# The meta keys' values of a pair of heads as one 96-row product of rounded parts

## The diff under test

The meta keys' rows become three rounded parts in one float32r product of 96 rows, which comes first in pv and covers both heads (128 output channels). Of the probabilities the rows 0 to 31 and 64 to 95 hold the rounded value and the rows 32 to 63 the rest after rounding; of the values the rows 0 to 63 hold the rounded value and the rows 64 to 95 the rest. To get them, the p_meta tile is written three times beside itself by GpSimd (96 columns), turned by TensorE as before, copied to pt_meta with rounding by ScalarE (meta_probs), and VectorE replaces the middle 32 rows by the difference (meta_probs_rest), in place of its copy of 32 rows but after score_lo and part_lo. The values' parts are made once a layer, by ScalarE and GpSimd. The meta queries' code moves its rows from 32 to 96, the staging copy writes six copies instead of two, and the memsets of the filled-up rows go. The scratch space for dynamic transfers becomes 1024 bytes instead of 8192.

```diff
@@ constants and buffers
-VS = SEQ + 3 * META
+PARTS = 3 * MV
+VS = SEQ + PARTS + META
...
-        PT = sb("PT", [P, 1024 + 512])
+        PT = sb("PT", [P, 1024 + 3 * P])
...
-        p_meta = sb("p_meta", [P, 2, 2, MV])
+        p_meta = sb("p_meta", [P, 2, 2, PARTS])
+        pt_meta = sb("pt_meta", [P, SEQ], F32R)
+        v_meta = sb("v_meta", [P, 6 * P], F32R)
@@ ScalarE
+                    if t == V_META_AT:
+                        act.wait_ge(aux_free, l * LAYER_A + (B1_AUX + V_IN_LAYER + 1))
+                        act.activation(v_meta[0:PARTS, :], v_tok[0:PARTS, 2, :], ACT.Copy).then_inc(v_meta_made, 1)
...
+                def meta_probs(p):
+
+                    act.wait_ge(turned1_out, l * PAIRS + p + 1)
+                    act.activation(pt_meta[0:PARTS, :], PS[0:PARTS, 7, 0:SEQ], ACT.Copy).then_inc(probsT_act, 1)
...
                     for j in (2 * s, 2 * s + 1):
                         split_hi(cb + (c + j + AHEAD), (sl + c + j + AHEAD) % RING)
+                        if j == 2 * s and s > 0:
+                            meta_probs(s - 1)
...
                 for s in range(BRANCH_C):
                     if s == 1:
+                        meta_probs(PAIRS - 1)
                         pair_hi(act, l, PAIRS - 1)
@@ TensorE
-                            mm = pe.transpose(PS[0:3 * META, b, 2 * P:3 * P], vs[:, 2 * P:VS], ident)
+                            mm = pe.transpose(PS[0:PARTS + META, b, 2 * P:3 * P], vs[:, 2 * P:VS], ident)
...
                     for qt in range(2):
-                        mm = pe.transpose(PS[0:MV, 7, qt * P:(qt + 1) * P], p_meta[:, p % 2, qt, :], ident)
+                        mm = pe.transpose(PS[0:PARTS, 7, qt * P:(qt + 1) * P], p_meta[:, p % 2, qt, :], ident)
                     mm.then_inc(turned1_out, 1)
 
                 def pv(p):
 
                     typ, t, _, _ = pair_tiles(p)
                     pe.wait_ge(probsT_dve, l * (2 * PAIRS) + 2 * p + 2)
+                    if p == 0:
+                        pe.wait_ge(v_meta_made, 2 * l + 2)
+                    vc = v_column(typ, t, 0)
+                    pe.matmul(PS[:, 7, 0:SEQ], v_meta[0:PARTS, vc:vc + P], pt_meta[0:PARTS, :], start=True, stop=False,
+                              skip_group_check=True)
                     for kt in range(2):
                         for b in range(2):
                             vc = v_column(typ, t, b)
-                            pe.matmul(PS[64 * b:64 * b + 64, 7, 0:SEQ], v_tok[:, kt, vc:vc + 64],
-                                      PT_b[b][:, kt * SEQ:(kt + 1) * SEQ], start=(kt == 0), stop=False)
-                    for b in range(2):
-                        vc = v_column(typ, t, b)
-                        mm = pe.matmul(PS[64 * b:64 * b + 64, 7, 0:SEQ], v_tok[:, 2, vc:vc + 64], PT2[:, 0:SEQ],
-                                       start=False, stop=True)
+                            mm = pe.matmul(PS[64 * b:64 * b + 64, 7, 0:SEQ], v_tok[:, kt, vc:vc + 64],
+                                           PT_b[b][:, kt * SEQ:(kt + 1) * SEQ], start=False, stop=(kt == 1), skip_group_check=True)
                     mm.then_inc(pv_out, 1)
@@ VectorE
-                step(dve.memset(v_tok[MV:2 * MV, 2, :], 0.0))
...
-                if q == 2 and u in (6, 7):
-                    r = MV if u == 6 else 2 * MV
-                    step(dve.memset(PT2[r:2 * r, 0:SEQ], 0.0))
-                if q == 2 and u == 9:
-                    step(dve.memset(v_tok[2 * MV:4 * MV, 2, :], 0.0))
...
                     dve.wait_ge(turned1_out, l * PAIRS + p + 1)
                     dve.tensor_copy(PT_b[1], PS[:, 6, 0:512]).then_inc(probsT_dve, 1)
-                    dve.tensor_copy(PT2[0:MV, 0:SEQ], PS[0:MV, 7, 0:SEQ]).then_inc(probsT_dve, 1)
+
+                def meta_probs_rest(p):
+
+                    dve.wait_ge(probsT_act, l * (2 * PAIRS) + 2 * p + 2)
+                    dve.tensor_tensor(pt_meta[MV:2 * MV, :], PS[MV:2 * MV, 7, 0:SEQ], pt_meta[MV:2 * MV, :].bitcast(F32),
+                                      ALU.subtract).then_inc(probsT_dve, 1)
...
                     if s < PAIRS - 1:
                         score_lo(s + 1)
                     part_lo(2 * s)
+                    meta_probs_rest(s - 1)
                     gate_out(2 * s + 1)
...
                         turned1(PAIRS - 1)
+                        meta_probs_rest(PAIRS - 1)
@@ GpSimd
                 for k in range(5):
                     turn_tile(k)
+                pool.wait_ge(roped, l * ROPES + 5)
+                pool.wait_ge(v_meta_made, 2 * l + 1)
+                pool.tensor_tensor(v_meta[2 * MV:PARTS, :], v_tok[2 * MV:PARTS, 2, :], v_meta[2 * MV:PARTS, :].bitcast(F32),
+                                   ALU.subtract).then_inc(v_meta_made, 1)
+                pool.wait_ge(v_meta_made, 2 * l + 2)
...
-                        pool.tensor_tensor(p_meta[:, s % 2, :, META * b:META * b + META], S4[:, s % 2, b, :, SEQ:L],
-                                           denp[:, i:i + 2].unsqueeze(2).to_broadcast([P, 2, META]), ALU.mult)
+                        parts = p_meta[:, s % 2, :, :].rearrange("p q (r k) -> p q r k", k=MV)
+                        pool.tensor_tensor(parts[:, :, :, META * b:META * b + META],
+                                           S4[:, s % 2, b, :, SEQ:L].unsqueeze(2).to_broadcast([P, 2, PARTS // MV, META]),
+                                           denp[:, i:i + 2].unsqueeze(2).unsqueeze(3).to_broadcast([P, 2, PARTS // MV, META]), ALU.mult)
```

More of the change, by code:

```diff
@@ L93 @@
 ROPE_AT = {10: [0], 11: [1], 13: [2], 14: [3], 16: [4]}
-SQRT_AT, ROOT_AT, HIGH_AT = 12, 15, 18
+SQRT_AT, ROOT_AT, HIGH_AT, V_META_AT = 12, 15, 18, 22
 QKV_EVENTS = {0: [("stat", 0)], 9: [("sumC", 0)], 19: [("castC", 0), ("castC", 1)]}
@@ L102 @@
 LAYER_A = 2 + AUX_QKV
+V_IN_LAYER = 1 + QKV_EVENT_LIST.index(("v", 5))
 CASTC_IN_LAYER = 1 + QKV_EVENT_LIST.index(("castC", 0))
@@ L263, in build @@
         PT_b = [PT[:, 0:512], PT[:, 512:1024]]
-        PT2 = PT[:, 1024:1536]
         PTm, PTm2 = Gf[:, 22 * L:22 * L + 256], Gf[:, 22 * L + 256:22 * L + 384]
@@ L369, in build @@
         router_w_ready = sem("router_w_ready")
-        dve_step, act_step, pool_step = sem("dve_step"), sem("act_step"), sem("pool_step")
+        dve_step, pool_step, v_meta_made = sem("dve_step"), sem("pool_step"), sem("v_meta_made")
         lam_products, lam_exp, exp1_done, logits1_ready = (
@@ L1057, in m_turned @@
                     if m == 1:
-                        act.activation(PTm[MV:MV + META, 0:192], PS[0:META, 6, 0:192], ACT.Copy).then_inc(m_probsT, 2)
+                        act.activation(PTm[PARTS:PARTS + META, 0:192], PS[0:META, 6, 0:192], ACT.Copy).then_inc(m_probsT, 2)
                         return
                     act.activation(PTm, PS[:, 6, 0:256], ACT.Copy).then_inc(m_probsT, 1)
-                    act.activation(PTm2[MV:MV + META, :], PS[0:META, 6, 256:384], ACT.Copy).then_inc(m_probsT, 1)
+                    act.activation(PTm2[PARTS:PARTS + META, :], PS[0:META, 6, 256:384], ACT.Copy).then_inc(m_probsT, 1)
                 def load_bias(p):
@@ L1786, in turn1 @@
                     pe.wait_ge(probs_ready, l * 24 + 2 * p + 2)
-                    pe.wait_ge(probsT_act, l * PAIRS + p + 1)
+                    pe.wait_ge(probsT_act, l * (2 * PAIRS) + 2 * p + 1)
                     for kt in range(2):
@@ L1845, in m_pv @@
                                 vc = v_column(1, t, b)
-                                mm = pe.matmul(PS[64 * b:64 * b + 64, 6, META * t:META * t + META], v_tok[MV:MV + META, 2, vc:vc + 64],
-                                               PTm[MV:MV + META, 48 * t + 32 * b:48 * t + 32 * b + META], start=True, stop=True)
+                                mm = pe.matmul(PS[64 * b:64 * b + 64, 6, META * t:META * t + META], v_tok[PARTS:PARTS + META, 2, vc:vc + 64],
+                                               PTm[PARTS:PARTS + META, 48 * t + 32 * b:48 * t + 32 * b + META], start=True, stop=True)
                     else:
@@ L1850, in m_pv @@
                             for b in range(2):
-                                vc, r = v_column(m, 0, b), slice(0, P) if kt < 2 else slice(MV, MV + META)
+                                vc, r = v_column(m, 0, b), slice(0, P) if kt < 2 else slice(PARTS, PARTS + META)
                                 probs = PTm[:, kt * P + 64 * b:kt * P + 64 * b + 64] if kt < 2 else PTm2[r, 64 * b:64 * b + 64]
@@ L2544, in _ @@
                         step(dve.tensor_tensor(dst, ps, rstd[:, 0:n], ALU.mult))
-                        dve.tensor_copy(vstage[i % 2][:, L:VS].rearrange("p (r k) -> p r k", r=2),
-                                        dst[:, SEQ:L].unsqueeze(1).to_broadcast([P, 2, META])).then_inc(out_free, 1)
+                        dve.tensor_copy(vstage[i % 2][:, L:VS].rearrange("p (r k) -> p r k", k=META),
+                                        dst[:, SEQ:L].unsqueeze(1).to_broadcast([P, PARTS // META, META])).then_inc(out_free, 1)
                     else:
```

(13 more changed lines are left out.)

## The computation

```python
# of each of the three attention branches, per head (64 channels)
p = softmax(concat([s_meta, s_win]))          # one branch has a sink logit in the denominator too
o = (einsum('bnhgqm,bmhd->bnqhgd', p[..., :META], vm)      # 16 meta keys
     + einsum('bnhgqk,bnkhd->bnqhgd', p[..., META:], vb))  # the tokens of the window
# of the mixer
up = einsum('blnc,ncd->blnd', branches, w_branch)
g = sigmoid(gates)                            # 3 * 1024 columns of n @ w_in
out = sum(g * up, axis=2) @ w_out
```

## Where the time went without the edit

| | before |
|---|---|
| median of 3 runs | 1626.86 us (1626.74 to 1627.43) |
| the profiled execution | 1627.5 us, span 1625.7 us |
| granted TensorE clock, mean | 0.998 |
| PE busy | 1613.0 us (99%) |
| DVE busy | 1185.9 us (73%) |
| ACT busy | 910.8 us (56%) |
| POOL busy | 315.6 us (19%) |
| chain that ended last, PE's share | 97% |
| 612 to 720 us (attention of the first layer): PE, DVE, ACT, POOL busy | 107.83, 84.90, 63.39, 49.58 us of 108 |
| 1270 to 1360 us (of the second): PE, DVE, ACT, POOL busy | 89.99, 70.88, 54.39, 50.96 us of 90 |
| weight load of a turn: 128x128 of the tokens, 128x32 of p_meta | 140 ns, 97 ns |
| mean of one p_meta product on POOL (128x32), 612 to 700 us | 502 ns |

### Profiler output for the unedited kernel

How to read it: one execution, slowest core, us unless ns; L and a number is a source line. 1 busy time by engine, 2 the same in 40 slices (tenths; PEclk the granted TensorE clock), 3 DMA queues, 4 the chain that set the end, 5 groups by cost and what they waited for, 6 DMA issues and landing times.

```text
span 1625.7 us, 33790 instructions
## 1 busy us (share of the span) xinstructions
PE 1613.0 (99%) x12606; PEld 1535.6 (94%) x12606; DVE 1185.9 (73%) x2000; ACT 910.8 (56%) x1501; POOL 315.6 (19%) x347
## 2 busy tenths in 40 slices
PE   9999999999999999999999999999999999999998
PEld 8898888899999998989999999999999898999998
DVE  7678888886655787868866657665568786887754
ACT  5567888854444566555544444444456665554543
POOL 1031222210002116424300010000103653520001
PEclk9999999999999999999999999999999999999999
DMA  8455999845555543435555555555545343565554
GB/s 290 141 186 190 334 349 368 297 151 173 175 173 177 163 154 119 142 109 165 189 174 175 173 170 181 171 177 171 179 159 176 120 156 120 180 196 189 183 184 139
DMA packets 88507, 301.59 MB, mean 186 GB/s; under 512 B 9553, under 2 KB 16721, under 8 KB 88017
## 3 DMA queue, kind: packets, MB, share of 16 engines
q1 hardware_dynamic: 84048, 295.93, 54.2%
q10 hardware_dynamic: 4352, 4.20, 0.9%
HBM read 298.74 MB, written 1.34 MB: 185 GB/s over the span
## 4 chain that ended last, share of the span: by engine, by line
PE 97%; DVE 1%; ACT 1%; DMA 0%; issue 0%; SPq 0%; DVEq 0%; ACTq 0%
PE PS L1160 25%; PE PS L1162 25%; PE PS L1161 25%; PE PS L1626 3%; PE PS L1625 3%; PE PS L1624 3%; PE PS L1806 1%; PE PS L1770 1%; PE PS L1780 1%; PE PS L1790 1%; PE PS L1810 1%; PE PS L1169 1%; PE PS L1570 0%; PE PS L1171 0%; PE PS L1170 0%; PE PS L1349 0%
## 5 line engine op out<-in xcount | busy, mean ns | idle before, releaser
L1969 DVE TENSOR_TENSOR w_lo<-raw,w_hi 128x1024 fp32r<-128x1024 f32 x486 | 611.2, 1262 | 200.1 <-ACT w_hi L614 139.7
L1160 PE MATMUL PS<-x_hi,w_hi 128*128 128x272 f32 (+1 forms) x2320 | 672.8, 290 | 3.0 <-DVE x_lo L1974 1.7
L1162 PE MATMUL PS<-x_hi,w_lo 128*128 128x272 f32 (+1 forms) x2320 | 662.8, 286 | 0.0
L1161 PE MATMUL PS<-x_lo,w_hi 128*128 128x272 f32 (+1 forms) x2320 | 660.9, 285 | 0.0
L1160 PEld LDWEIGHTS PS<-x_hi,w_hi 128*128 128x128 f32 x2320 | 437.0, 188 | 9.2 <-issue 4.5
L1161 PEld LDWEIGHTS PS<-x_lo,w_hi 128*128 128x128 f32 x2320 | 437.9, 189 | 0.3
L1162 PEld LDWEIGHTS PS<-x_hi,w_lo 128*128 128x128 f32 x2320 | 437.1, 188 | 0.0
L614 ACT ACTIVATE w_hi<-raw 128x1024 fp32r<-128x1024 f32 x326 | 339.9, 1054 | 140.5 <-PE PS L1162 124.7
L618 ACT ACTIVATE w_hi<-raw 128x1024 fp32r<-128x1024 f32 x160 | 169.8, 1061 | 224.1 <-PE PS L1162 224.1
L1160 PE MATMUL PS<-a_hi,w_hi 128*128 128x272 f32 (+1 forms) x1024 | 292.3, 285 | 0.0
L1162 PE MATMUL PS<-a_hi,w_lo 128*128 128x272 f32 (+1 forms) x1024 | 292.2, 285 | 0.0
(11 more groups left out here) (406 smaller groups left out, 1884.0 us busy)
## 6 DMA issues: line engine op xcount, KB each, us to landing
raw<-stream SPq DMA_DIRECT2D x486, 512.0 KB, 3.5
G<-stream SPq DMA_DIRECT2D x60, 512.0 KB, 5.4
biasB<-rpbz ACTq DMA_DIRECT2D x16, 256.0 KB, 3.8
G<-b1mats SPq DMA_DIRECT2D x2, 1024.0 KB, 7.3
raw<-stream SPq DMA_DIRECT2D x6, 256.0 KB, 6.0
h<-xT SPq DMA_DIRECT2D x4, 272.0 KB, 4.7
mat<-mats SPq DMA_DIRECT2D x1, 1080.0 KB, 5.0
out<-qk SPq DMA_DIRECT2D x3, 256.0 KB, 2.5
```

Source lines behind the costliest of these rows:

```text
L1160: pe.matmul(ps, hi, rh, start=first, stop=False)
L1161: pe.matmul(ps, hi, rl, start=False, stop=False)
L1162: return pe.matmul(ps, lo, rh, start=False, stop=last)
L1969: dve.tensor_tensor(w_lo[:, slot, :], raw_at(n) if isinstance(n, int) else raw[:, slot, :], w_hi[:, slot, :].bitcast(F32), ALU.subtract).t ...
```

## Forecast, written ahead of the run

TensorE was taken to bound the kernel, on 97% of the chain. Waits of 14 us less 5.5 us gained made it 8.5 us slower, 1635 us, with a range of 1628 to 1643 us.

## Timing with the edit

The kernel now needs 1.5% more time.

The changed kernel took 1650.35 us (median of 5 runs, 1649.69 to 1652.34) beside 1627.35 us for the kernel before (1626.74 to 1627.98). The ratio is 1.0146, 95% interval 1.0135 to 1.0157: 23.0 us slower. The profiled execution has a span of 1648.5 us instead of 1625.7 us.

What follows compares the result with a forecast made beforehand.

Steps and rivals of the forecast that it cites:

- TensorE sets the end, and a wait given to it is lost: Whole kernel: TensorE is on 97% of the chain and busy for all but 0.2 us of the attention stretches.
- The new product and the wider turn of p_meta gain TensorE 0.25 us in a pair: In each pv: 0.33 us less for products, 0.08 us more for the turn; over 24 pairs 6 us gained.
- The product's part: In each pv: four plain instructions, 0.46 us, give way to one float32r product of 0.125 us, 0.33 us less.
- The 0.08 us for the wider turn: TensorE's turn of p_meta in each pair: perhaps 0.08 us more, from weight loads of 97 and 140 ns.
- The wider turns of the values: TensorE's turns of the values: half a microsecond lost, taken off the 6 us gained over 24 pairs.
- Part_lo ended 12 us, summed, behind the start of pv in the trace of before, and that is the wait: Before pv, over 22 stages: 7.8 us in the first layer and 4.1 us in the second become TensorE's wait.
- The 0.33 us that the copy leaves free about pays for the subtraction: VectorE's order: dropping the 32-row copy frees 0.33 us, about the subtraction's cost, leaving some 0.8 us wait in the stage read.
- GpSimd's longer products add 2 us: GpSimd's products get longer and hold score_lo up more, raising the summed waits from 12 us to 14 us.

## Review

### Why the prediction had the direction and the cause right and the size wrong

Main cause, shown: TensorE, which sets the end, needs VectorE's subtraction for the new product, the first of its block of products with the values (pv), and VectorE runs the subtraction only behind two other pieces of work (the splits score_lo and part_lo) that TensorE does not need yet. In the kernel before, moving only VectorE's 32-row copy of the meta keys' probabilities to that place cost 20.0 us (1646.44 us instead of 1626.49); the whole change costs 23.0 us. In the changed kernel, moving the subtraction and ScalarE's rounding copy ahead of that work gave 1623.36 us, 3.1 us less than the kernel before. The view of waits of the changed kernel has 23.1 us on the new product, and none there before. The 20.0 us are no share of the 23.0 us: the changed kernel's waits are longer, and the cheaper product gives part of them back.

In the names used below, score_lo and part_lo are VectorE's splits of the next scores' operands and of a weight chunk; a stage is one of 12 steps in each of two layers, one for each pair of heads; the last gate matmul is TensorE's last instruction ahead of pv; the subtraction is VectorE's last step in making the new product's operand. Where a stretch around pv is named, it goes from the start of the last gate matmul to the start of the first instruction behind pv; 22 of the 24 stages have a part_lo ahead of the subtraction.

Point by point:

- **TensorE sets the end, and a wait given to it is lost.** Right: the stretches around pv grew by 22.5 us over the 24 pairs and the span by 22.8 us. Nothing of the waits was absorbed later.
- **The new product and the wider turn of p_meta gain TensorE 0.25 us in a pair.** About right, a little small. In the one stage of each layer without a wait, stage 11, the stretch from the last gate matmul to what follows pv is 1.35 us instead of 1.66, so 0.31 us, 7.4 us over 24 pairs instead of the 6 us (5.5 us net) of the prediction. The product's part was forecast at 0.33 us. The 0.08 us for the wider turn were not there: from the start of the second head's turns to the next gate matmul it is 0.57 us both before and after, though the weight load grew from 97 to 126 ns. The wider turns of the values, put at 0.5 us, can't be told apart: all that the span grew by outside these stretches is 0.3 us.
- **Part_lo ended 12 us, summed, behind the start of pv in the trace of before, and that is the wait.** The sum was right as a reading (7.8 and 4.1 us), but it was used for a kernel in which VectorE and GpSimd meet at other moments. In the changed kernel part_lo's end alone costs TensorE 15.9 us.
- **"The 0.33 us that the copy leaves free about pays for the subtraction."** This is the step that failed. The subtraction takes 0.42 us, and with its hand-overs TensorE starts 0.50 us after part_lo's end in nearly each stage with a wait; over the 22 stages that is 9.3 us of TensorE's time, as in some stages part_lo had ended early enough to hide a part. Nothing paid for it. The distance from the start of the last gate matmul ahead of pv to part_lo's end, summed over the 22 stages, is 14.8 us before and 16.1 us after, where 0.33 us less in each would have made it 7.5. The time taken from the front of VectorE's order did not reach the end of that order. With the copy alone moved, in the kernel before, 2.8 us of the 7.3 reached it (12.0 us). In 11 of 22 stages part_lo took 1.7 us or more (4 before).
- **GpSimd's longer products add 2 us.** With GpSimd's p_meta products narrow as before, and all else as changed, the kernel took 1648.25 us instead of 1650.35, but the intervals of the two ratios overlap (1.0119 to 1.0153 and 1.0135 to 1.0157). In the profiled executions the stretches around pv fell from 62.2 to 57.9 us. The size is open between nothing and some 4 us.
- **Left out altogether:** after a wait pv takes 1.33 us instead of 1.23 (some 2 us over 20 stages), while the plain float32 products of before took 1.45 us without a wait and, in the run with only the copy moved, after one; the last pair of each layer also waits, since ScalarE's new copy comes late there, 0.7 and 0.9 us; and once, after 4.5 us idle, the granted clock was 0.50 for some 3 us, which at half speed is about 1.5 us (0.9 us of it within pv).

In sum the stretches around pv are 39.6 us before and 62.2 us in the changed kernel. The waits and what hangs on them were 62.2 - 32.4 = 29.8 us (32.4 being 24 times 1.35 us), and the prediction had 14. They are 15.9 us for part_lo's end, 9.3 us for the subtraction behind it, 1.6 us in the two last pairs and 3.0 us of longer pv. Less the 7.2 us gained (39.6 - 32.4), that is 22.5 us against the predicted 8.5.

The sharing between VectorE and GpSimd was told from the traces. In stage 5 of the second layer, with only the copy moved, GpSimd's 512-column product started 0.24 us ahead of part_lo, and part_lo took 2.06 us instead of 1.20; in the kernel before, where VectorE's splits ran at full pace, the same product took 2.91 us instead of 1.04. The Trainium skill, "SBUF — State Buffer", section "SBUF: two separate sides", describes an exclusive lock on a port pair: a VectorE operation with two SBUF inputs and a GpSimd operation that reads SBUF cannot run together, and the one that starts first holds it for its whole instruction. The trace of the moved copy agrees: part_lo ended 1.08 us behind GpSimd's end. The trace of the kernel before agrees that one of the two gave way, but not on which: GpSimd's product has its start recorded 0.11 us ahead of score_lo, and it was the product that gave way, to score_lo and part_lo. In stage 6 of the first layer, with 0.31 us between the starts, it was score_lo that gave way (1.64 us for its two instructions instead of 0.76). Starts on GpSimd are rough in the profile. A copy from PSUM does not have two SBUF inputs, and the trace agrees that it leaves GpSimd alone: the product at 1310.42 took 1.04 us across the copy of 1310.80 to 1311.49. That the lock, and not something else, is what kept part_lo's end from moving forward was read from the traces; no run isolated it.

### What to carry to other kernels

When an operand that the bounding engine waits for gets a new last step, look where that step stands in its engine's program order: work ahead of it that TensorE does not need yet can become a wait. Put the step ahead of the look-ahead work; here that, with ScalarE's copy put forward too, turned 23.0 us of loss into 3.1 us of gain. The look-ahead work then ends later, so check when it is needed: once, for 0.98 us, TensorE waited for it. And do not book the time freed at the front of such an order as arriving at its end when a second engine's operations can hold its operations up: the trace of before shows who went first then, not who will.

### What the runs showed of the hardware

- VectorE's 128x1024 split and the GpSimd 128x512 product that overlapped it took 1.20 and 2.91 us in one run, 2.06 and 1.22 us in another. GpSimd's record started first in both: 0.11 us ahead of VectorE's splits where the product was held up, 0.24 us ahead of the 128x1024 split where the split was.
- TensorE's wider turn (a weight load of 96 instead of 32 columns, 126 instead of 97 ns) did not lengthen the sequence around it, 0.57 us both times.
- A float32r product of 96 rows and 256 columns that follows float32r matmuls directly started 0.12 to 0.13 us behind the last of them, and the whole block of products with it was 1.23 us instead of 1.45. After a wait that block was 1.33 us, while the block of plain float32 products was 1.45 us in both cases.
- In the stage with 4.51 us without a matmul the granted clock was 0.50 from 660 to 663 us, and the block took 2.22 us.
